# Two-block kernel: another bank order in the first row of the output projection, the pool tiles out of PSUM in pairs, and another order of the last attention heads

**Profile.** The page is one execution under the profiler, slowest core; times in us unless marked ns, Lnnn a source line. Parts: engine busy times, 40 slices in busy tenths (PEclk is TensorE's granted clock), DMA queues, the critical chain, the costliest instruction groups (busy, mean ns, idle before and its releaser), DMA issues.

```text
span 2211.2 us, 27940 instructions
## 1 busy us (share of the span) xinstructions
PE 2182.3 (99%) x11714; PEld 1870.5 (85%) x11714; DVE 1305.8 (59%) x1586; ACT 1009.6 (46%) x1179; POOL 50.9 (2%) x75
## 2 busy tenths in 40 slices
PE   7999999999999999999999999999999999999998
PEld 6888788888888888888898889878888888888886
DVE  7757647777777776444655665456555555444444
ACT  5444436555555554344554444445333334333343
POOL 1030000000000000000001000000000000000000
PEclk9999999999999999999999999999999999999999
DMA  9554555665556555555576555546666665555552
GB/s 305 160 159 153 191 190 172 202 198 177 198 178 195 186 191 191 191 189 190 153 218 196 167 172 191 190 134 210 190 188 188 186 187 190 189 190 189 190 189 96
DMA packets 267871, 410.05 MB, mean 185 GB/s; under 512 B 6630, under 2 KB 246310, under 8 KB 249313
## 3 DMA queue, kind: packets, MB, share of 16 engines
q1 hardware_dynamic: 264672, 395.47, 54.7%
q0 software_dynamic: 2352, 11.47, 1.5%
q10 hardware_dynamic: 720, 1.32, 0.2%
HBM read 406.12 MB, written 2.11 MB: 185 GB/s over the span
## 4 chain that ended last, share of the span: by engine, by line
PE 96%; DVE 2%; DMA 1%; ACT 1%; issue 1%; DVEq 0%; SPq 0%; ACTq 0%
PE bank L1354 34%; PE bank L1367 17%; PE bank L1391 11%; PE bank L1396 11%; PE bank L1392 11%; PE bank L1357 2%; PE bank L1358 2%; PE bank L1369 2%; DMA raw<-in_w_in 1%; PE bank L1246 1%; ACT whi L400 1%; PE bank L1200 0%; DVE M L1136 0%; DVE wlo L687 0%; PE bank L1279 0%
## 5 line engine op out<-in xcount | busy, mean ns | idle before, releaser
L687 DVE TENSOR_TENSOR wlo<-raw,whi 128x2048 fp32r<-128x2048 f32 (+1 forms) x374 | 857.1, 2293 | 800.6 <-ACT whi L400 800.6
L400 ACT ACTIVATE whi<-raw 128x2048 fp32r<-128x2048 f32 (+1 forms) x374 | 715.9, 1916 | 819.6 <-PE bank L1396 440.6
L1354 PE MATMUL bank<-hh,whi 128*128 128x512 f32 x3392 | 825.3, 396 | 14.6 <-ACT whi L400 10.9
L1354 PEld LDWEIGHTS bank<-hh,whi 128*128 128x128 f32 x3392 | 626.4, 189 | 146.4 <-ACT whi L400 10.8
L1367 PEld LDWEIGHTS bank<-hh,wlo 128*128 128x128 f32 x3392 | 429.7, 188 | 17.5 <-DVE wlo L687 0.4
L1367 PE MATMUL bank<-hh,wlo 128*128 128x256 f32 x3392 | 435.0, 281 | 0.0
L1391 PE MATMUL bank<-whi,hh 128*128 128x512 f32 x1088 | 429.8, 395 | 2.2 <-DVE M L832 2.2
L1392 PE MATMUL bank<-whi,hh 128*128 128x512 f32 x1088 | 428.3, 394 | 0.0
L1396 PE MATMUL bank<-wlo,hh 128*128 128x512 f32 x1088 | 274.3, 394 | 0.0
L1391 PEld LDWEIGHTS bank<-whi,hh 128*128 128x128 f32 x1088 | 205.1, 189 | 51.0 <-issue 2.4
L1392 PEld LDWEIGHTS bank<-whi,hh 128*128 128x128 f32 x1088 | 205.1, 189 | 46.7
(11 more groups left out here) (221 smaller groups left out, 883.3 us busy)
## 6 DMA issues: line engine op xcount, KB each, us to landing
raw<-in_mlp_w SPq DMA_DIRECT2D x128, 1024.0 KB, 5.4
raw<-in_ffn_w_up SPq DMA_DIRECT2D x88, 1024.0 KB, 5.0
raw<-in_ffn_w_down SPq DMA_DIRECT2D x44, 1024.0 KB, 4.8
raw<-in_w_in SPq DMA_DIRECT2D x34, 1024.0 KB, 5.5
raw<-in_fox_w_in SPq DMA_DIRECT2D x32, 1024.0 KB, 5.3
raw<-in_fox_w_in SPq DMA_DIRECT2D x16, 1032.0 KB, 5.4
raw<-in_w_out SPq DMA_DIRECT2D x16, 1024.0 KB, 4.8
raw<-in_fox_w_out SPq DMA_DIRECT2D x16, 1024.0 KB, 4.7
```

The lines of the kernel that those rows point to most:

```text
L400: e.activation(whi[i % RING][:, 0:n], raw[i % RAW][:, 0:n], ACT.Copy).then_inc(s_hi, 1)
L687: e.tensor_tensor(wlo[i % RING][:, 0:n], raw[i % RAW][:, 0:n], whi[i % RING][:, 0:n].bitcast(F), ALU.subtract).then_inc(s_lo, 1)
L1354: e.matmul(bank[b][:, :], wh[:, k, s], hh[:, kk, :], start=kk == 0, stop=False)
```

**Old kernel.**

- time, median of 3 runs (range): 2212.95 us (2211.09 to 2214.64)
- profiled execution: own time / span: 2212.98 / 2211.2 us
- PE busy: 2182.3 us (99%)
- PEld busy: 1870.5 us (85%)
- DVE busy: 1305.8 us (59%)
- ACT busy: 1009.6 us (46%)
- POOL busy: 50.9 us (2%)
- HBM read and written, mean rate: 406.12 MB and 2.11 MB, 185 GB/s
- chain that ended last: PE 96%, DVE 2%, DMA 1%, ACT 1%, issue 1%

**Task.**

```python
# block 1
h = rmsnorm(x); p = h @ w_in                       # 2048 -> 4352
y_a = pool_mixer(p[:, :512])                       # 4 groups of 128 channels, windows 2, 4, 8, 16
#   per group: (windowed mean - token) @ w_pool + b, times scale
y_b = hyena_mixer(p[:, 512:2816])                  # width-3 convolutions, long convolution by DFT
y_c = spatial_gating(p[:, 2816:])                  # gelu, layernorm(v), 128x128 mixing, u * gate
x = x + concat(y_a, y_b, y_c) @ w_out              # 2048 -> 2048, "the output projection"
x = x + (silu(gate) * val) @ ffn_w_down            # gate, val = dwconv3(rmsnorm(x) @ ffn_w_up)
x = rmsnorm(x)
# block 2
q, k, v, f = rmsnorm(x) @ fox_w_in                 # 16 heads of 128
a = softmax(q k^T * scale + forget-gate bias, causal) @ v
x = x + rmsnorm(a @ fox_w_out)
x = x + rmsnorm(relu(rmsnorm(x) @ w1) ** 2 @ w2)
```

**Modification.** Three things are changed. In the first row of the first output projection the chunks go in the order 3, 1, 2, 0 (banks 2 and 3, 6 and 7, 0 and 1, 4 and 5) instead of 0, 1, 3, 2. The two pool groups of a pair of banks are both taken out of PSUM before the sums of the first begin: ScalarE copies both small parts, VectorE adds both (into slots 0 and 3 of `pp`, counted by a new semaphore), and the matmul groups wait for these additions; the pool product's bias and scale (`pool_mix`) then come behind the next group's sums. The last heads' products run in plain order 9 to 15 behind the last unit, where before 9 and 10 stood in the side work of the last unit and 11, 15, 12, 13, 14 behind it; on ScalarE this puts the copy of the last part of v (L629) ahead of the copies of heads 9 and 10.

```diff
@@ -82,11 +82,11 @@
     15: [("dft", 0)], 16: [("dft", 1)], 17: [("dft", 2)], 18: [("dft", 3)], 19: [("late", 0)],
     20: [("norm_mean", 0)], 21: [("norm_square", 0)], 22: [("norm_root", 0)], 23: [("norm_apply", 0)],
     24: [("idft", 0), ("idft", 1)], 25: [("idft", 2), ("idft", 3)], 26: [("idft", 4), ("idft", 5)],
-    27: [("pool", 0), ("pool", 1)], 28: [("pool_mix", 0), ("pool", 2)], 29: [("pool_mix", 1), ("pool", 3)],
+    27: [("pool", 0), ("pool2", 1)], 28: [("pool", 2), ("pool_mix", 0)], 29: [("pool2", 3), ("pool_mix", 1)],
     30: [("pool_mix", 2)], 31: [("pool_mix", 3), ("mix", 0)], 32: [("early", 0), ("mix", 1)], 33: [("mix", 2), ("mix", 3)],
     51: [("up_r", 0), ("split", 55)], 53: [("up_r_out", 0)], U_DOWN - 2: [("early", 1)],
     182: [("gains", 0)], 183: [("gain_squares", 0)], 184: [("both_r", 0)], 185: [("ahead", 188)], 186: [("both_r_out", 0)],
-    194: [("sums", 0)], 228: [("early", 2), ("values", 8)], 229: [("values", 9), ("values", 10)],
+    194: [("sums", 0)], 228: [("early", 2), ("values", 8)],
     252: [("x2_squares", 0)], 254: [("x2_squares", 1)],
     257: [("mlp_r", 0)], U_W2 - 2: [("early", 3)],
 }
@@ -95,8 +95,7 @@
     for _n, _what in enumerate(("scores", "divide", "turn") + (("values",) if _j < 4 else ())):
         SIDE[196 + 4 * _j + _n] = [(_what, 2 * _j), (_what, 2 * _j + 1)]
 LAST_MIX = (4, 5)
-LAST_VALUES = (11, 15, 12, 13, 14)
-VALUES_ORDER = (*range(8), 8, 9, 10, *LAST_VALUES)
+LAST_VALUES = range(9, NH)
 
 
 CONV = {key: n for n, key in enumerate(
@@ -107,8 +106,12 @@
 V_ORDER = {7: 0, 0: 1, 1: 2, 2: 3, 3: 4, 4: 5, 5: 6, 6: 7}
 
 
-
-ROWS = ((U_OUT, KD, (0, 1, 3, 2)), (U_DOWN, FF // P, (1, 0, 2, 3)), (U_FO, KD, (3, 0, 1, 2)), (U_W2, FF2 // P, (1, 0, 2, 3)))
+POOLED = (0, 5, 11, 18, 26)
+VALUES_V = (*[10] * 8, 12, 12, 14, 14, 16, 16, 16, 14)
+
+
+
+ROWS = ((U_OUT, KD, (3, 1, 2, 0)), (U_DOWN, FF // P, (1, 0, 2, 3)), (U_FO, KD, (3, 0, 1, 2)), (U_W2, FF2 // P, (1, 0, 2, 3)))
 ROW0 = (0, 16, 60, 76)
 BANKS = ((4, 5), (6, 7), (0, 1), (2, 3))
 QS = [(j, h) for j in range(4) for h in range(2)]
@@ -247,8 +250,8 @@
         s_cvs, s_gus, s_pgs, s_qks, s_ms, s_ginr, s_relu = (sem(n) for n in ("s_cvs", "s_gus", "s_pgs", "s_qks", "s_ms", "s_ginr", "s_relu"))
         s_cv0, s_cvr, s_cv1, s_cv2, s_z, s_silu, s_fact = (sem(n) for n in ("s_cv0", "s_cvr", "s_cv1", "s_cv2", "s_z", "s_silu", "s_fact"))
 
-        s_gv, s_mean, s_nsq, s_napp, s_mix, s_mixb, s_mixd, s_gu, s_gelu, s_pg, s_pm, s_pd = (
-            sem(n) for n in ("s_gv", "s_mean", "s_nsq", "s_napp", "s_mix", "s_mixb", "s_mixd", "s_gu", "s_gelu", "s_pg", "s_pm", "s_pd"))
+        s_gv, s_mean, s_nsq, s_napp, s_mix, s_mixb, s_mixd, s_gu, s_gelu, s_pe, s_pg, s_pm, s_pd = (
+            sem(n) for n in ("s_gv", "s_mean", "s_nsq", "s_napp", "s_mix", "s_mixb", "s_mixd", "s_gu", "s_gelu", "s_pe", "s_pg", "s_pm", "s_pd"))
 
         s_ahi, s_alo, s_row, s_xsum = (sem(n) for n in ("s_ahi", "s_alo", "s_row", "s_xsum"))
 
@@ -279,7 +282,7 @@
 
             if stage == 0:
                 return (s_pd, c + 1) if c < 4 else (s_idftd, 2 * (c - 4) + 2) if c < 10 else (s_mixd, c - 9)
-            return ((s_fact, c + 1), (s_pvt, VALUES_ORDER.index(c) + 1 if c < 16 else 0), (s_m2, c + 1))[stage - 1]
+            return ((s_fact, c + 1), (s_pvt, c + 1), (s_m2, c + 1))[stage - 1]
 
         def hycols(blk):
             return [col("hyw", w * 18 + blk) for w in range(3)], col("hyb", blk)
@@ -461,7 +464,7 @@
 
             def values(h):
                 b = 4 + h % 2 if h < 8 else 4 + h % 4
-                e.wait_ge(s_pv, VALUES_ORDER.index(h) + 1)
+                e.wait_ge(s_pv, h + 1)
                 e.activation(actT[:, h, :], bank[b][:, 0:T], ACT.Copy).then_inc(s_pvt, 1)
 
             def side(i):
@@ -500,8 +503,9 @@
                         e.wait_ge(s_unit, U_IN + 2 * (12 + n // 2) + 2)
                         e.wait_ge(s_pad, 4)
                         if n:
-                            e.wait_ge(s_pg, (0, 6, 13, 21)[n])
-                        small_terms(n, pp[:, 0, 16:16 + T]).then_inc(s_pgs, 1)
+                            e.wait_ge(s_pg, POOLED[n])
+                        for m in (0, 1):
+                            small_terms(n + m, pp[:, 3 * m, 16:16 + T]).then_inc(s_pgs, 1)
                     elif what == "early":
                         for k in range(3):
                             input_high(n, k)
@@ -835,21 +839,22 @@
                 e.wait_ge(s_gelu, j + 1)
                 e.tensor_tensor(actT[:, 10 + j, :], mb[:, j % 2, :], actT[:, 10 + j, :], ALU.mult).then_inc(s_mixd, 1)
 
-            pooled = [0]
+            def pool_out(n):
+
+                e.wait_ge(s_unit, U_IN + 2 * (12 + n // 2) + 2)
+                for m in (0, 1):
+                    a0 = pp[:, 3 * m, 16:16 + T]
+                    e.wait_ge(s_pgs, n + m + 1)
+                    e.tensor_tensor(a0, bank[n + m][:, 0:T], a0, ALU.add).then_inc(s_pe, 1)
 
             def pool_group(g):
-                c, at = 16, pooled[0]
-                a0, cur, nxt, dd = pp[:, 0, :], pp[:, 0, :], pp[:, 1, :], cx[:, g, :]
-                e.wait_ge(s_unit, U_IN + 2 * (12 + g // 2) + 2)
-                e.wait_ge(s_pad, 4)
+                c, at = 16, POOLED[g]
+                a0, nxt, dd = pp[:, 3 * (g % 2), :], pp[:, 1, :], cx[:, g, :]
+                cur = a0
                 e.wait_ge(s_edge, 16)
-                if g:
-                    e.wait_ge(s_pg, at)
-                e.wait_ge(s_pgs, g + 1)
-                e.tensor_tensor(a0[:, c:c + T], bank[g][:, 0:T], a0[:, c:c + T], ALU.add).then_inc(s_pg, 1)
-                e.wait_ge(s_pg, at + 1)
+                e.wait_ge(s_pe, g + 1)
                 e.tensor_tensor(a0[:, c:c + T], a0[:, c:c + T], rb[:, :], ALU.mult).then_inc(s_pg, 1)
-                at += 2
+                at += 1
                 for n in range(g + 1):
                     sh = 1 if n == 0 else 1 << (n - 1)
                     left, right, w = -sh, 0 if n == 0 else sh, 2 << n
@@ -863,7 +868,6 @@
                 e.tensor_tensor(cur[:, c + T - 8:c + T], cur[:, c + T - 8:c + T], edge[:, 16 * g + 8:16 * g + 16], ALU.mult).then_inc(s_pg, 1)
                 e.wait_ge(s_pg, at + 2)
                 e.scalar_tensor_tensor(dd, cur[:, c:c + T], 1.0 / (2 << g), a0[:, c:c + T], ALU.mult, ALU.subtract).then_inc(s_pg, 1)
-                pooled[0] = at + 3
 
             def both_r():
                 e.wait_ge(s_ss, 4)
@@ -989,6 +993,9 @@
                     elif what == "idft":
                         idft(n)
                     elif what == "pool":
+                        pool_out(n)
+                        pool_group(n)
+                    elif what == "pool2":
                         pool_group(n)
                     elif what == "pool_mix":
                         e.wait_ge(s_pm, n + 1)
@@ -1214,9 +1221,9 @@
                 p = PT[:, h % 2 if h < 8 else h - 6, :]
                 c = slice(h * P, h * P + P)
                 e.wait_ge(s_pt, h + 1)
-                e.wait_ge(s_v, 10 if h < 8 else 12 if h < 10 else 14 if h in (10, 11, 15) else 16)
+                e.wait_ge(s_v, VALUES_V[h])
                 if h >= 12:
-                    e.wait_ge(s_pvt, VALUES_ORDER.index(h - 4) + 1)
+                    e.wait_ge(s_pvt, h - 3)
                 e.matmul(bank[b][:, 0:P], vt[:, 0, c], p[:, 0:P], start=True, stop=True)
                 e.matmul(bank[b][:, P:T], vt[:, 0, c], p[:, P:T], start=True, stop=False)
                 e.matmul(bank[b][:, P:T], vt[:, 1, c], p[:, T:384], start=False, stop=True).then_inc(s_pv, 1)
@@ -1312,7 +1319,7 @@
                         e.matmul(bank[b][:, 0:T], Qq[:, 0, s], Sm[:, 0, :], start=False, stop=False)
                         e.matmul(bank[b][:, 0:T], Qq[:, 1, s], Sm[:, 1, :], start=False, stop=True).then_inc(s_idft, 1)
                     elif what == "pool_mix":
-                        e.wait_ge(s_pg, (6, 13, 21, 30)[n])
+                        e.wait_ge(s_pg, POOLED[n + 1])
                         e.wait_ge(s_idftd, 2 * (4, 5, 2, 3)[n] + 1)
                         e.matmul(bank[4 + n][:, 0:T], wpool[:, n, :], cx[:, n, :], start=True, stop=True).then_inc(s_pm, 1)
                     elif what == "mix":
@@ -1418,7 +1425,7 @@
                     return s_gv, 2 * j + n + 1
                 if kind == "gu":
                     return s_gu, 2 * j + n + 1
-                return s_pg, (0, 6, 13, 21)[2 * j + n] + 1
+                return s_pe, 2 * j + n + 1
 
             for u, g, half in groups(U_IN, len(IN_GROUPS)):
                 b = 2 * (g % 2)
@@ -1461,7 +1468,7 @@
                     turn(1, 3)
             for h in LAST_VALUES:
                 values(h)
-            rows(2, [(s_v, 15), (s_v, 16), (s_v, 13), (s_v, 14), *[(s_pvt, VALUES_ORDER.index(h) + 1) for h in (12, 13, 14, 15)]])
+            rows(2, [(s_v, 15), (s_v, 16), (s_v, 13), (s_v, 14), *[(s_pvt, h + 1) for h in (12, 13, 14, 15)]])
 
             e.wait_ge(s_yg, 1)
             for _ in range(12):
```

**Forecast.** TensorE, busy 99% of the span, was taken as the bound, so only its waits could be won: 1.8 + 3.9 + 0.9 = 6.6 us, giving 2206.3 us, 8 times in 10 within 2203.6 to 2210.0.

**Effect.** The kernel needs nearly the same time, 0.3% less.

| | before | after |
|---|---|---|
| time, median of 7 runs (range) | 2212.95 us (2211.09 to 2214.64) | 2205.83 us (2205.63 to 2206.09) |
| profiled execution: span | 2211.2 us | 2203.9 us |
| PE busy | 2182.3 us | 2180.1 us |

The ratio is 0.997, with a 95% interval of 0.996 to 0.9979: the kernel is faster by 7.1 us, where 6.6 were forecast. Lines have moved by a few: the high matmuls of a unit are L1361 now (L1354 before), the low ones L1374 (L1367), the matmuls of a row L1398, L1399 and L1403 (L1391, L1392, L1396), the mixing sum L836 (L832), the copy of a head L468 (L465) and the first matmul of a head's product L1227 (L1220).

What follows compares the result with a forecast made beforehand.

Steps and rivals of the forecast that it cites:

- 1.8 us at the pool tiles: Pool tiles: two waits for VectorE go, 1.07 us for the second and 0.7 for the first with its slow restart.
- 3.9 us at the first row of the output projection: First row of the output projection: idle time and slow clock both go, 2.19 + 1.75 = 3.9 us.
- 0.9 us at the last attention heads: Attention's end: head 15's 0.90 us wait for ScalarE goes, since v is copied first and every bank is free in time.
- the release of bank 4: First row: VectorE frees bank 4 after 2.19 us; banks 4 and 5, put last, come 2.8 us later.
- all of it slow clock: First row: sixteen matmuls took 5.59 us against some 3.85 at full clock; the slow clock's removal was put at 1.75 us.
- The step that was small: First row and last heads: the idle times of 2.19 and 0.90 us were taken as what removing the waits themselves wins.
- The forecast's case for a slower kernel: Later units: paired copies delay a split, TensorE idles in new places at 4 us each; three give 2218 us; slower 0.03.

**Why the prediction was right, and where its terms were small.**

The kernel became 7.1 us faster, 2205.83 against 2212.95 us, where 2206.3 us was forecast: a sum of 1.8 us at the pool tiles, 3.9 us at the first row of the output projection and 0.9 us at the last attention heads.

**The main cause is one wait and the slow clock behind it.** TensorE was 99% busy, so the gain could come only from its few waits and from matmuls that ran slow, which count as busy. The largest wait that the change touches was in the first row of the output projection, where TensorE stood 2.19 us until VectorE had freed bank 4, a PSUM bank that the row writes, and then ran at half speed. With the old order of chunks put back alone, the kernel took 2210.01 us, 4.2 us more than with the whole change, with the 2.19 us of idle time and a granted clock of 0.50 behind it. With the new order the other six banks are written first, bank 4 is free 0.59 us and bank 5 0.26 us before it is wanted, and the clock stays at 1.00. The forecast timed only the release of bank 4; the closer margin is that of bank 5.

**The price of that wait was nearly double its length.** In the kernel before, the matmuls of 512 columns started 0.43 us apart from 254.97 to 257.53 us, where they start 0.23 us apart at full clock. The sixteen matmuls of the row took 5.59 us before and 3.81 us after, 1.78 us less, where the forecast had 1.74 (5.59 less an estimated 3.85). The forecast called all of it slow clock; about 0.16 us was a short wait for bank 5, so the clock accounted for about 1.6 us of the 4.2. The Trainium skill, page "TensorE: Matmul & The Clock Gate", section "What's actually happening", says that the engine's clock is gated to 1.2 GHz after idleness and passes 2.4 GHz while it is busy; the trace agrees on the two levels, with granted clocks of 0.50 and 1.00. The same page, section "Wait — 56ns, not 53.3ns?", gives 426.7 ns between matmuls of 512 columns at the lower clock; the 0.43 us of this trace agree.

**It wasn't the transfer of x.** That load, 2 MB of the kernel's input, falls in the same stretch of the new kernel, where the DMA engines moved 397 GB/s in all with the clock at 1.00, and the low clock came back when only the order of four chunks was changed.

**The pool tiles gave what was said.** With both pool tiles of a pair out of PSUM before the windowed sums, the start times of the units (the 1 MB pieces of weights) show 1.82 us won, against 1.8 forecast; with this part alone undone the kernel took 2207.63 us, 1.8 more. The two idle times that the profile printed in brackets there, 0.53 and 0.74 us, add up to only 1.27 us. The rest is the restart: the matmuls on the two sides of the second wait started 1.32 us apart instead of 0.25, and it was from such start times that the forecast had its 1.8.

**The last heads gave more than was said.** The forecast took the 0.90 us of idle time as the whole price. From start to start, the stretch of the last heads became 1.13 us shorter, and with the old order of heads and of v's copy put back the kernel took 2207.13 us, 1.3 more. The first row's idle time was mis-sized in the same way: 2.19 us by the bracket, 2.43 us by start times. The step that was small is thus the same in both: the bracket counts from the modelled end of the last matmul, but where nothing is waited for the next one starts some 0.2 us before that end (the row's first matmul in the new kernel at 249.35, with the mixing matmuls ending at 249.60). At the heads about 0.07 us more lies in the first matmuls behind the wait. With 0.24 and 0.23 us added in these two places the sum is 7.1 us instead of 6.6.

**The parts add up, and nothing was given back.** TensorE's busy time fell by 2.2 us, most of it the slow clock, and its idle time by 5.1. The three runs with one part undone cost 4.18, 1.80 and 1.30 us, 7.28 in sum, where the whole change brought 7.12. Between the first row and the last heads, over 1100 us, the lead of the new kernel stayed at 6.1 us. The forecast's case for a slower kernel was that pairing the pool copies would hold up a later split and open new waits with the slow clock behind each; TensorE's list of waits has no new entry.

**What to carry to other kernels.**

On an engine that is busy 99% of the time, list its waits one by one and price each from start to start, against the same instructions where they run unbroken; in all three places here the idle time in the bracket was less than what the wait cost, and at the largest the wait and what followed it cost 4.2 us for a bracket of 2.19. When a stage opens by writing many PSUM banks in turn, order them by when each comes free: the banks whose readers finish last go last. Here that added no work, and the twelve matmuls that went first (2.88 us) covered the whole wait. Take results out of PSUM before starting the long work on them. On the engine that frees banks, don't let an unrelated copy stand between a result and the copy that frees its bank (here a 0.84 us copy of v between two heads; this was measured only together with the new order of the heads).

**What the runs showed that had not been expected.**

- A wait of 1.17 us in the first row, behind four matmuls, left the clock at 1.00 and cost 2.0 us in all; the wait of 2.19 us in the same row was followed by a clock of 0.50 in both kernels that have it (the one before, and the new one with the old chunk order), and cost 4.2 us. Moving part of the work ahead of a wait gained more than the part hidden (2.2 us for 0.9 us of matmuls). What decides between the two, the length or the work ahead, stays open.
- The new kernel's times lie within 0.5 us of each other (2205.63 to 2206.09, 7 runs), those of before within 3.4 us (2211.13 to 2214.49, 31 runs): 8 of the 31 between 2211.13 and 2211.74, none from there to 2212.55. The medians of the two groups lie 1.5 us apart, near the 1.6 us of the slow clock, so the clock may not fall behind the wait in every execution. But with the last heads alone put back, where no wait is left in the first row, 3 of 10 executions were also about 1.6 us above the others, so such a step has at least one other place. No execution of before's lower group or of that upper group was traced, and the cause of both stays open.
